# A fourth slot for rounded weight tiles, three tiles prepared ahead, and the small transfers issued from ScalarE's queue

### What is the reference?

```python
for l in range(DEPTH):
    x = layer_norm(alpha * x + 0.5 * swiglu(x, ffn_w_gate[l, 0], ffn_w_up[l, 0], ffn_w_down[l, 0]), ...)
...
def mixer_sublayer(h, ...):
    proj = jnp.matmul(h, w_in)
    u_pool, u_conv, c_q, c_kv, k_r, g_logits = jnp.split(proj, IN_SPLITS, axis=-1)
    gates = jax.nn.sigmoid(g_logits.reshape(B, S, N_BRANCH, D) + b_gate)
    y_pool = jnp.matmul(pool_mixer(u_pool, pool_w, pool_scale), pool_proj)
    y_conv = jnp.matmul(conv_module(u_conv, conv_dw, conv_b, conv_ln_g, conv_ln_b), conv_proj)
    y_mla = jnp.matmul(mla(c_q, c_kv, k_r, cos, sin, q_norm_g, w_uq, kv_norm_g, w_ukv), mla_proj)
    merged = gates[:, :, 0] * y_pool + gates[:, :, 1] * y_conv + gates[:, :, 2] * y_mla
    return jnp.matmul(merged, w_out)
...
h = layer_norm_2(DEEPNORM_ALPHA_2 * h + y, ln1_g[i], ln1_b[i])
e = jnp.matmul(p[i], ple_proj[i]) * jax.nn.sigmoid(jnp.matmul(h, ple_gate[i]))
m = moe_ffn(h, w_router, router_bias, exp_w_up[i], exp_w_down[i])
h = layer_norm_2(DEEPNORM_ALPHA_2 * h + m + e, ln2_g[i], ln2_b[i])
```

### What was edited?

There is a fourth pair of slots `whi`, `wlo`, and tiles are prepared three ahead in place of two (`NS`, `LOOK`). All transfers that GpSimd issued are now issued by ScalarE, at set places in its program and after the same events; GpSimd's other work is unchanged. The scratch for GpSimd's DMA descriptors is set to 512 bytes. (`load_gb` and `normed` stand in `scalar` as they stood in `gpsimd`.)

```diff
--- before.py
+++ after.py
@@ -130,7 +130,7 @@
     _o += _w
 NPAR = _o
 ROWS = 8 + 16 + 768
-NR, NS, LOOK, OPEN = 4, 3, 2, 0
+NR, NS, LOOK, OPEN = 4, 4, 3, 0
 CHUNKS = FF // 256
 AR = 10500
 
@@ -1186,6 +1186,13 @@
                     copy(xhi[:, 4 * q:4 * q + 4, 128 * t:128 * t + 128],
                          blocks(place["turn", n, t, q][:, :], 128)).then_inc(*act.up(("xhi", n, q, t)))
 
+            def load_gb(n, k):
+                e.dma_start(gbv, A["ln"][k:k + 1, :].broadcast_to((128, 2 * D))).then_inc(*gb_in.up(("gb", n)))
+
+            def normed(n):
+                for t in range(2):
+                    need.wait_ge(*dve.at("x", n, t, 1))
+
             def square(n, t):
 
                 need.wait_ge(*act.now())
@@ -1336,37 +1343,53 @@
             w.upto(0)
             need.wait_ge(*xT2_in.at("xT"))
             copy(xhi[:, 4:8, :], xTr[:, 4:8, :]).then_inc(*act.up(("xhi", 0, 1, 0), ("xhi", 0, 1, 1)))
-            ffn(0, between={4: rotary, 6: lambda: mem_round(0)})
+            ffn(0, between={2: lambda: load_gb(0, 0), 4: rotary, 6: lambda: mem_round(0)})
             square(1, 0)
             turned(1, 0)
             square(1, 1)
             memory_keys(0)
             memory_values(0)
             turned(1, 1)
+            normed(1)
+            load_gb(1, 1)
             conv_mixer()
             w.rows(4, tail=True)
             square(2, 0)
             turned(2, 0)
             square(2, 1)
             opening(2)
+            normed(2)
+            load_gb(2, 2)
             ffn(1, True, {6: lambda: mem_round(1)})
             square(3, 0)
             turned(3, 0)
             square(3, 1)
             memory_keys(1)
             opening(3)
+            normed(3)
+            load_gb(3, 3)
             ffn(2, True)
             square(4, 0)
             turned(4, 0)
             square(4, 1)
             memory_values(1)
             turned(4, 1)
+            normed(4)
+            e.dma_start(hn, A["rows"][:, 24:792].broadcast_to((128, 768))).then_inc(*hn_in.up(("hn",)))
             mlstm_mixer()
+            need.wait_ge(*dve.at("mix", 1, 0))
+            load_gb(4, 4)
             w.rows(4, {0: mlstm_turned}, tail=True)
             square(5, 0)
             turned(5, 0)
             square(5, 1)
             opening(5)
+            normed(5)
+            load_gb(5, 5)
+            for t in range(2):
+                need.wait_ge(*dve.at("xT", 5, 0, t))
+                need.wait_ge(*dve.at("xT", 5, 1, t))
+            e.dma_start(gin, A["ln"][6:7, :].broadcast_to((128, 2 * D))).then_inc(*gbin_in.up(("gin",)))
             ffn(3, True)
             square(5.5, 0)
             square(6, 0)
@@ -1509,11 +1532,15 @@
             w.tile()
             for j in range(4):
                 gate_sigmoid(1, j)
+            need.wait_ge(*dve.at("convT"))
+            e.dma_start(pTr, blocks(A["pT"][:, :], T)).then_inc(*p_in.up(("pT",)))
             for i in range(2):
                 w.tile()
                 for j in (2 * i, 2 * i + 1):
                     need.wait_ge(*dve.at("sum", j))
                     copy(mhi[:, 2 * j:2 * j + 2, :], mgb[:, 2 * j:2 * j + 2, :]).then_inc(*act.up(("mergedhi", j)))
+            need.wait_ge(*pool.at("m02", 3))
+            load_gb(6, 7)
             need.wait_ge(*p_in.at("pT"))
             copy(hhi[:, 0, :, :], pTr).then_inc(*act.up(("pThi",)))
             w.rows(4, tail=True)
@@ -1525,6 +1552,9 @@
                 for n in range(2):
                     from_bank(("ple", t, n), pp[:, t, 512 * n:512 * n + 512], flat, ("pp", t, n))
             turned(7, 1)
+
+            normed(7)
+            load_gb(7, 8)
 
 
             w.tile()
@@ -2333,9 +2363,6 @@
                 ins.then_inc(*pool.up(*events))
                 need.wait_ge(*pool.now())
 
-            def load_gb(n, k):
-                e.dma_start(gbv, A["ln"][k:k + 1, :].broadcast_to((128, 2 * D))).then_inc(*gb_in.up(("gb", n)))
-
             def rstd_of(n, t):
                 need.wait_ge(*dve.at("ve", n, t))
                 e.tensor_tensor(rstd[:, t:t + 1], ve[:, t:t + 1], mhalf[:, 0:1], ALU.pow).then_inc(*pool.up(("rstd", n, t)))
@@ -2344,30 +2371,21 @@
                 for t in range(2):
                     need.wait_ge(*dve.at("x", n, t, 1))
 
-            need.wait_ge(*raw_in[3].at("raw", 3))
-            load_gb(0, 0)
             then(e.memset(mhalf[:, :], -0.5))
             for t in range(2):
                 rstd_of(1, t)
-            normed(1)
-            load_gb(1, 1)
             need.wait_ge(*act.at("query", 0))
             for q in range(2):
                 e.memset(cz[q][:, :, 0:2], 0.0).then_inc(*pool.up(("cz", q)))
             for t in range(2):
                 rstd_of(2, t)
-            normed(2)
-            load_gb(2, 2)
             for t in range(2):
                 rstd_of(3, t)
-            normed(3)
-            load_gb(3, 3)
             for t in range(2):
                 rstd_of(4, t)
 
 
             normed(4)
-            e.dma_start(hn, A["rows"][:, 24:792].broadcast_to((128, 768))).then_inc(*hn_in.up(("hn",)))
             then(e.memset(sel, 0.0))
             e.affine_select(out=sel, in_=sel, compare_op=ALU.not_equal, fill=1.0, base=0, pattern=[[-1, 4], [0, 128]],
                             channel_multiplier=1).then_inc(*pool.up(("sel",)))
@@ -2391,16 +2409,8 @@
                 for t in range(2):
                     ins = e.tensor_scalar(hb[:, t, h, :], hb[:, t, h, :], hmv[:, t, h, 0:1], hve[:, 1, h, t:t + 1], ALU.subtract, ALU.mult)
                 ins.then_inc(*pool.up(("head", h)))
-            need.wait_ge(*dve.at("mix", 1, 0))
-            load_gb(4, 4)
             for t in range(2):
                 rstd_of(5, t)
-            normed(5)
-            load_gb(5, 5)
-            for t in range(2):
-                need.wait_ge(*dve.at("xT", 5, 0, t))
-                need.wait_ge(*dve.at("xT", 5, 1, t))
-            e.dma_start(gin, A["ln"][6:7, :].broadcast_to((128, 2 * D))).then_inc(*gbin_in.up(("gin",)))
             rstd_of(5.5, 0)
             rstd_of(6, 0)
             rstd_of(5.5, 1)
@@ -2456,17 +2466,11 @@
             e.memset(ones, 1.0 / 512).then_inc(*pool.up(("ones",)))
             need.wait_ge(*dve.at("vc"))
             e.tensor_tensor(vc[:, 2:4], vc[:, 0:2], mhalf[:, 0:2], ALU.pow).then_inc(*pool.up(("vc",)))
-            need.wait_ge(*dve.at("convT"))
-            e.dma_start(pTr, blocks(A["pT"][:, :], T)).then_inc(*p_in.up(("pT",)))
             for j in range(4):
                 need.wait_ge(*dve.at("m2", j))
                 e.tensor_tensor(G0[j], G0[j], G2[j], ALU.add).then_inc(*pool.up(("m02", j)))
-            need.wait_ge(*pool.at("m02", 3))
-            load_gb(6, 7)
             for t in range(2):
                 rstd_of(7, t)
-            normed(7)
-            load_gb(7, 8)
 
 
             then(e.memset(sel4, 0.0))
@@ -2657,7 +2661,7 @@
     import concourse.bacc as _bacc
     from concourse.bass_utils import run_bass_kernel_spmd as _run
 
-    nc = _bacc.Bacc("TRN2", target_bir_lowering=False, num_devices=1)
+    nc = _bacc.Bacc("TRN2", target_bir_lowering=False, num_devices=1, dynamic_dma_scratch_size=512)
     arrays, aps = {}, {}
     for name, a in lay_out(inputs).items():
         a = np.ascontiguousarray(a)
```

### What does the profiler show before the change?

How to read it: one execution, slowest core, us unless ns; L and a number is a source line. 1 busy time by engine, 2 the same in 40 slices (tenths; PEclk the granted TensorE clock), 3 DMA queues, 4 the chain that set the end, 5 groups by cost and what they waited for, 6 DMA issues and landing times.

```text
span 1627.7 us, 24341 instructions
## 1 busy us (share of the span) xinstructions
PE 1558.7 (96%) x10238; PEld 1432.5 (88%) x10238; DVE 1061.5 (65%) x1320; ACT 862.6 (53%) x1172; POOL 146.9 (9%) x167
## 2 busy tenths in 40 slices
PE   7999999999999999999999999898699989999996
PEld 7999999899999999989979999798699778888885
DVE  5455566655546545555775454759756878989997
ACT  5344354444444444356544444447476657777774
POOL 0000000000000000001410000046342230000000
PEclk9999999999999999999999999899799999999998
DMA  9555454555555555442456455345334559998992
GB/s 377 187 187 192 162 190 164 198 216 191 182 182 195 194 181 182 143 138 105 146 208 229 181 184 176 111 165 183 109 105 169 204 218 340 368 361 327 365 360 112
DMA packets 48068, 333.15 MB, mean 205 GB/s; under 512 B 5712, under 2 KB 5840, under 8 KB 10192
## 3 DMA queue, kind: packets, MB, share of 16 engines
q1 hardware_dynamic: 46496, 321.43, 54.3%
q0 software_dynamic: 1456, 10.09, 1.5%
HBM read 330.45 MB, written 1.05 MB: 204 GB/s over the span
## 4 chain that ended last, share of the span: by engine, by line
PE 85%; DVE 9%; ACT 3%; issue 1%; DMA 0%; POOL 0%; SPq 0%; DVEq 0%; ACTq 0%
PE psw L505 55%; PE psy L505 28%; DVE wlo L1648 4%; DVE kT L2038 2%; PE psw L508 2%; ACT whi L1128 1%; DVE xlo L1657 0%; DMA raw<-in_ws 0%; ACT xhi L1128 0%; ACT ar L1128 0%; DVE x L1725 0%; POOL rstd L2341 0%; DVE x L1738 0%; DVE gsel L2214 0%; ACT gb L1217 0%
## 5 line engine op out<-in xcount | busy, mean ns | idle before, releaser
L1648 DVE TENSOR_TENSOR wlo<-raw,whi 128x1024 fp32r<-128x1024 f32 (+2 forms) x552 | 644.4, 1212 | 320.0 <-ACT whi L1128 318.8
L1128 ACT ACTIVATE whi<-raw 128x1024 fp32r<-128x1024 f32 (+2 forms) x552 | 540.6, 1030 | 425.4 <-PE psw L505 279.3
L505 PE MATMUL psw<-xhi,whi 128*128 128x256 f32 (+2 forms) x1928 | 552.1, 286 | 13.9 <-DVE wlo L1648 9.2
L505 PE MATMUL psw<-xlo,whi 128*128 128x256 f32 (+2 forms) x1928 | 548.4, 284 | 0.0
L505 PE MATMUL psw<-xhi,wlo 128*128 128x256 f32 (+2 forms) x1928 | 548.3, 284 | 0.0
L505 PEld LDWEIGHTS psw<-xhi,whi 128*128 128x128 f32 (+2 forms) x1928 | 367.0, 190 | 18.8 <-DVE wlo L1648 9.2
L505 PEld LDWEIGHTS psw<-xlo,whi 128*128 128x128 f32 (+2 forms) x1928 | 367.1, 190 | 2.1
L505 PEld LDWEIGHTS psw<-xhi,wlo 128*128 128x128 f32 (+2 forms) x1928 | 366.7, 190 | 0.7
L505 PE MATMUL psy<-whi,hhi 128*128 128x512 f32 x480 | 161.6, 391 | 1.7 <-ACT ar L1128 1.7
L505 PE MATMUL psy<-wlo,hhi 128*128 128x512 f32 x480 | 161.2, 390 | 0.0
L505 PE MATMUL psy<-whi,hlo 128*128 128x512 f32 x480 | 161.1, 390 | 0.0
(11 more groups left out here) (311 smaller groups left out, 1732.8 us busy)
## 6 DMA issues: line engine op xcount, KB each, us to landing
raw<-in_ws SPq DMA_DIRECT2D x252, 1024.0 KB, 4.9
ar<-in_ws SPq DMA_DIRECT2D x32, 1024.0 KB, 7.2
raw<-in_ws SPq DMA_DIRECT2D x17, 768.0 KB, 4.3
gb<-in_ln POOLq DMA_DIRECT2D x8, 1024.0 KB, 6.9
raw<-in_ws SPq DMA_DIRECT2D x4, 672.0 KB, 4.0
ar<-in_memT SPq DMA_DIRECT2D x2, 1024.0 KB, 13.0
ar<-in_xT SPq DMA_DIRECT2D x2, 512.0 KB, 5.2
raw<-in_ws SPq DMA_DIRECT2D x2, 512.0 KB, 6.6
```

The lines of the kernel that those rows point to most:

```text
L505: return e.matmul(o, l, rr, start=start, stop=stop)
L1128: return e.activation(o, i, ACT.Copy, **k)
L1648: e.tensor_tensor(wlo[i % NS][:, c0:c1], raw_t[slot[i]][:, c0:c1], whi[i % NS][:, c0:c1].bitcast(f32), ALU.subtract).then_inc(*made.up((i, ...
```

### What were the times without the change?

| | before |
|---|---|
| time, median of 3 runs (lowest to highest) | 1627.28 us (1624.58 to 1629.85) |
| time of the profiled execution | 1629.45 us |
| its span | 1627.7 us |
| PE busy | 1558.7 us (96%) |
| PEld busy | 1432.5 us (88%) |
| DVE busy | 1061.5 us (65%) |
| ACT busy | 862.6 us (53%) |
| POOL busy | 146.9 us (9%) |
| mean granted TensorE clock | 0.984 |
| moved by DMA | 333.15 MB, 205 GB/s; of it 10.09 MB by q0 (software_dynamic, GpSimd's transfers) |

### What was predicted before the run?

TensorE sets the time, busy 1558.7 of 1627.7 us. Short wlo waits and norm openings sum to at most 2.5 + 1.3 = 3.8 us, part handed to the next wait; 2.3 us taken, predicting 1625.0 us, range 1620.0 to 1629.5.

### Did it help?

The kernel needs nearly the same time, 0.16% less.

| | before | changed |
|---|---|---|
| time, median (lowest to highest), first comparison, 20 runs each | 1628.21 us (1624.41 to 1630.68) | 1624.83 us (1623.30 to 1627.99) |
| ratio, 95% interval | | 0.9984 [0.9978, 0.9990] |
| time of the profiled execution | 1629.45 us | 1627.01 us |
| its span | 1627.7 us | 1625.3 us |
| PE busy | 1558.7 us | 1557.1 us |

The kernel became faster by 0.16% (ratio 0.9984), within the 0.3% that the forecast took as its middle case; the interval leaves out 1, so the gain is small but not noise. The medians differ by 3.4 us and the means by 2.6 us. The spread of single executions, 6 us before and 5 us after, is larger than the difference, so the traces have to say where it comes from. Each trace is one execution; the two compared here differ by 2.4 us.

What follows compares the result with a forecast made beforehand.

Steps and rivals of the forecast that it cites:

- middle case: Whole kernel: time within 0.3% of the kernel before, chance 0.68.
- Only gaps that end on a rounded tile can be won; the first tile's 9.2 us stays: TensorE's 69 us of gaps: only those ending on a rounded tile count; the first tile's 9.2 us waits for its load.
- The steady program does not move, since each call makes one tile and waits for the same tile of TensorE: Convolution taps: VectorE's schedule stays, as each call waits for the same TensorE tile; the 12.8 us mlo wait stays.
- The three short waits for wlo are worth 2.5 us at most, and part goes to the next wait: TensorE's wlo waits after the first tile: at most 2.5 us to win, part of the gain handed to the next wait.
- Five openings of layer norms give 1.3 us: Layer norms, prepared with a smaller look: 0.26 us wait for the tile, five such openings, at most 1.3 us.
- What the norms gain is the wait for the tile, not the tile's work taken out: Inside layer norms: one tile leaves the stretch; TensorE stands about 1 us for xlo, only 0.26 us for the tile.
- The transfers count for nothing: Transfers moved to ScalarE: mostly wait for events its neighbours await anyway; GpSimd never holds TensorE by issuing; counted 0.
- The strongest way to the other side, 1634 us: late loads at the start and new waits in ScalarE's order: Start and several stages: fifth tile's late load and ScalarE waits open gaps, about 1634 us; slower had chance 0.09.

### Why the forecast of a small gain was right, and which of its steps were not

The forecast was a change within 0.3%, with a gain of some 2 us, and that is what came: 3.4 us in the first comparison (1628.21 to 1624.83 us, ratio 0.9984 [0.9978, 0.9990]) and 1.3 us in the second (1628.05 to 1626.79 us, ratio 0.9989 [0.9981, 0.9998]). That the 2.3 us forecast lie so near the 2.4 us between the two traces is in part luck: the ready tiles gave 2.3 us, and a gain and losses that the forecast did not count, 1.5 us against 1.4 us, cancel.

**Main cause.** The kernel is bound by TensorE, and preparing three weight tiles ahead removes only the few moments at which TensorE stood for a tile: 0.6 us at the first layer norm, 0.3 us each at the openings of norms 2 and 5, 1.0 us at the first tile of the last output projection near 1272 us, 2.3 us together. One further block of 52 matmuls near 745 us ran 1.5 us faster because the clock stood at 1.2 GHz for 3.4 us there in place of 6.8 us. Against that stand 0.25 us between norm 5 and the end of the attention, 0.44 us in the routing, and a start that was 0.7 us later in one trace of the changed kernel and 0.4 us in another; the sum is the 2.4 us between the two spans. All steps but the start came again within 0.15 us in a second trace of the changed kernel. With the transfers moved and nothing else, the time was 1628.32 us (ratio 1.0002 [0.9991, 1.0014]); with the fourth slot but a look of two it was 1628.11 us (1.0000 [0.9987, 1.0013]). In the traces of both the waits for tiles were still there, and with a look of three they were gone. So the gain belongs to the look of three, which the fourth slot makes possible. A kernel with the slot and the look but with the transfers left to GpSimd was not run.

**"Only gaps that end on a rounded tile can be won; the first tile's 9.2 us stays."** Right. Four waits for wlo, 11.7 us, became one of 8.9 us, which waits for the load.

**"The steady program does not move, since each call makes one tile and waits for the same tile of TensorE."** Right but for one place. In the convolution taps, where VectorE is the limit, TensorE's wait of 12.8 us for mlo is 12.8 us after the change too. In the 280 us of experts the two kernels keep their distance. In the routing VectorE's schedule did move: it was still making a tile when TensorE's result for the router's selection came, and TensorE's wait for the selection grew from 0.51 to 0.94 us. That is the loss of 0.44 us there.

**"The three short waits for wlo are worth 2.5 us at most, and part goes to the next wait."** The bound held, and the part can be named. The waits of 0.4 and 0.7 us gave 0.63 and 1.01 us, more than their labels, since the gaps around them closed as well. The wait of 1.41 us in the routing gave nothing: between the router's selection and the first expert's hidden values VectorE makes four tiles in both kernels, so TensorE came earlier to the same wait, and it went from 2.88 to 4.11 us.

**"Five openings of layer norms give 1.3 us."** Mis-sized: 0.6 us. The 0.26 us seen at one opening were multiplied by five, but only norms 2 and 5 gave them. At norm 3 TensorE's weight load stood 0.22 us for the tile before the change and stands 0.22 us after it, so nothing was won (the matmuls behind it began at 509.74 us before and 509.50 us after, a lead of 0.24 us, as behind norm 2); at norm 6 there was no such wait. The 9.8 us of waits for xlo that the forecast gave to the layer norms held 1.3 us of the kernel's start.

**"What the norms gain is the wait for the tile, not the tile's work taken out."** Right for norms 1, 2 and 5. With the look raised inside the norms too, VectorE made its 2.36 us tile inside norm 2 again and the gain of 0.32 us stayed. A tile's place can cost, though: at norm 4 the same edit made TensorE wait 1.76 us for xlo in place of 1.12 us. That kernel lost everything (1629.18 us, ratio 1.0007 [0.9998, 1.0016]) at norm 7, the one before the router: a tile of 2.53 us now stood ahead of xlo where there had been none, TensorE waited 2.17 us in place of 1.12 us, and the granted clock had a mean of 0.83 over the next 10 us. With norm 7 alone put right the time was 1626.76 us, the same as the changed kernel beside it, 1626.79 us.

**"The transfers count for nothing."** Right for the time. The scales of the layer norms land 4.9 us after their issue from ScalarE's queue and 6.9 us from GpSimd's (medians of eight), and nothing in TensorE's waits moved with it. The Trainium skill, "DMA: Bandwidth & Descriptors", section "SWDGE vs HWDGE vs iDMA", says that descriptors made in hardware are set up faster than those GpSimd computes. The direction of the two medians agrees; the traces do not tell the set-up from the transfer itself.

**The clock was not in the sum.** The forecast counted waits alone, and 1.5 us of the 2.4 us between the traces came from the clock. The block of 52 matmuls took 8.56 or 8.57 us in four traces with a look of three (the changed kernel twice, and two variants) and 10.08 or 10.10 us in three traces with a look of two. So it went with the look in every trace.

That the look sets it is not shown, though. Other stretches at 1.2 GHz changed their length between two kernels with the same look of two (near 1345 us 3.4 us in the kernel before and 6.8 us in the one with a fourth slot). And the three traces with a look of two are alike in their mean clock, 0.984. The kernel before had a mean clock of 0.983 or 0.984 in 34 of the 52 executions whose clock is on record (1627.9 to 1631.1 us) and 0.987 in the other 18 (1624.2 to 1627.2 us, no longer than the changed kernel). None of the latter was traced, so whether the long stretch at 1.2 GHz is in them is open, and with it whether the look shortens it in every execution or only makes long ones rarer. What in TensorE's work ahead of 740 us makes the difference is open too: its idle time in that window is 1.0 us in both kernels, in front of the block.

The clock also sets the start, by the spacing of TensorE's matmuls (the profile's clock row is 1.00 there): in three traces (the kernel before and the changed one twice) their starts close up from 0.21 to 0.12 us apart between 17.0 and 18.3 us, and in the trace of a variant with tiles inside the norms they had closed up by 13.5 us; that execution was 2.4 us ahead of the changed kernel's first trace by 18.3 us, and its span was 2.3 us shorter. One start can be worth as much as the whole change.

The Trainium skill, "TensorE: Matmul & The Clock Gate", section "What's actually happening", says that activity releases the throttle and that the monitor runs on its own time and does not start anew with the kernel. The traces agree as far as they go: by that spacing each begins at the lower clock, the clock rose at another time in each, and it fell behind gaps, though not behind each (none fell behind the waits of 1.0 to 1.1 us at norms 2 to 4).

**"The strongest way to the other side, 1634 us: late loads at the start and new waits in ScalarE's order."** It did not come. At the start the second load landed 0.24 us later than before, and nearly all the rest of the 0.7 us there is the clock. The only other sign may be the wait for x in the double norm near 1036 us, 5.0 us before and 5.4 us in every kernel with the look of three; with the transfers alone moved it stayed at 5.0 us, so the look and not ScalarE's waits goes with it.

### What carries over to other kernels?

Before adding a buffer, list the waits that end on the thing that it buffers, take off those that wait for the first load, and look at what TensorE would wait for next: here some 3.8 us of candidates in 69 us of gaps gave 2.3 us, and about 1 us once the losses elsewhere are taken off. A slot and a look are two changes, and a slot without the look gave nothing. In a program-ordered pipeline depth pays where other work shares the engines: going down to two slots and a look of one cost 103 us in the one execution that was taken, some 17 us of it in the experts and nearly all the rest at norms, mixers and routing, next to nothing in the plain SwiGLU steps; and one preparation put ahead of a value that TensorE waits for can give back all that the depth has won.

### What did the runs show of the hardware that was not expected?

A gap that grows by 1 us can cost more than 1 us. With one tile put ahead of xlo in norm 7 the wait grew from 1.12 to 2.17 us, but the kernel fell back by 2.2 us against the changed one (from 0.06 us behind it at 1281 us to 2.3 us at the end of the span), as part of the following 10 us ran at 1.2 GHz. A wait for xlo that grew from 1.12 to 1.76 us at norm 4 brought no fall of the clock. So a forecast to a tenth of a per cent has to ask of each gap whether the clock falls behind it, and needs the traces of several executions to tell.
